# A blocked triangular inverse with its columns stored level by level, two chunks to a product

## The chip, the cores and the metric

The kernel runs on one core of a Trainium2 chip. The metric is the device time of one execution in microseconds (us). TensorE (PE in the rows; PEld is its weight load) multiplies, VectorE (DVE), ScalarE (ACT) and GpSimd (POOL) do the elementwise work, SyncE (SP) issues the transfers.

## The reference

One decoder layer over 1024 positions of width 1024: a projection to all branches, three mixers (gated MLP, gated DeltaNet, stick-breaking attention), a gated sum of them, an output product and a feed-forward part. The change lies in the DeltaNet mixer, whose chunked form is

```
kk = jnp.einsum('bhnid,bhnjd->bhnij', kc, kc)
a_strict = jnp.where(strict, bc[..., :, None] * kk * decay, 0.0)
lhs = a_strict + jnp.eye(c, dtype=f32)
sol = lax.linalg.triangular_solve(lhs, rhs, left_side=True, lower=True, unit_diagonal=True)
u_val, w_kd = sol[..., :dv], sol[..., dv:]
qk = jnp.where(tri, jnp.einsum('bhnid,bhnjd->bhnij', qc, kc) * decay, 0.0)
...
def step(state, inp):
    v_new = u_i - jnp.einsum('bhcd,bhde->bhce', w_i, state)
    o = jnp.einsum('bhcd,bhde->bhce', qd_i, state) + jnp.einsum('bhcj,bhje->bhce', qk_i, v_new)
    state = state * jnp.exp(gl_i)[..., None, None] + jnp.einsum('bhcd,bhce->bhde', kt_i, v_new)
```

There are 4 heads of 128 channels. The kernel works in chunks of 128 positions, so 8 chunks a head, and inverts the 128 by 128 unit triangular matrix of each chunk by itself.

## The kernel before

Nearly all products are the large projections: a weight tile is split into an upper and a lower part, and each step of such a product is three matmuls with 512 moving columns (lines 378 to 380). The DeltaNet mixer is woven into twelve pairs of those projections, 384 such steps in all. A list of numbers, `DN_SLOTS`, says how the steps are spread: behind each small piece of DeltaNet work every engine calls `beside()`, and the class `Beside` gives out as many steps as the number for that place asks for (the sum of the list stands for the 384). The same steps give ScalarE the evictions and upper splits of the projections (`act_beside`) and VectorE the lower splits (`dve_beside`, line 356). These steps are called fillers below. There is no scheduler; each engine's program is written out in order, and semaphores join them.

For each head `i` the small work is a list of stages, `DN_STAGES`. Each stage is done for two groups `g` of four chunks, in the bank `d_bank[g]`; `dn_prod[g]` counts what TensorE has produced there, `dn_taken[g]` what has been taken out, and a stage's products wait for the stage before to be taken. The stages are `gram` (k times k), `qk`, `kT`, `vT`, then the inversion, then `w` and a scan over the eight chunks. In the first stages the number list gives fillers behind each group (2, 3, 1, 2, 1, 2, 1, 5); from then on both groups run back to back and fillers follow the second.

The inversion doubles the solved blocks six times. Level `lev` takes three stages:
- `x`: four products a group (line 1808), the masked matrix `d_B` times the level's 64 low columns, which lie strided in `d_T`; ScalarE copies the result to `d_X`, which is the memory of `d_gB` (line 1312). `d_B` is made by GpSimd with a mask (line 2777).
- `y`: four products (line 1813, at the last level line 1811), the transposed inverse `d_TT` times `d_X`; VectorE subtracts the result from the low columns of `d_T` (line 2289, at the last level line 2286).
- `t`: four transposes (line 1806) and a copy by ScalarE (line 1315) to have `d_TT` again. A first `t0` follows the start that VectorE makes from a mask (lines 2280 and 2281).

At `gram` VectorE multiplies by the decay (line 2269); behind the second group of heads 1 to 3 it also finishes the head before (lines 2243 and 2247), and only then takes `qk` (line 2273). Ahead of the mixers a chain through VectorE and ScalarE makes the decay `bd_g`, which a small product (line 1685) waits for.

Of the kernel before, what the change touches and what calls it, by code (L numbers as in the profile page):

```python
# [57 lines left out]
def hybrid_decoder_layer(nc, xT, w_stream, w_bd, w_spT, cols_in, consts_in, outT):  # L58
# [21 lines left out]
    with top:  # L80
# [16 lines left out]
        bd_egc = sb("bd_egc", [P, 4, NCH])  # L97

# [30 lines left out]
        with scope[0]:  # L129
# [13 lines left out]
            d_T = sb("d_T", [P, NCH, P])  # L143
# [6 lines left out]
            sb("kept_attention", [P, 1944])  # L150
            d_in = [sb(f"d_in{s}", [P, 3 + S]) for s in range(3)]
            d_x.append(sb("d_x2", [P, S]))
        d_X, d_B = d_gB, d_bB
        d_o = d_T[:].rearrange("p n c -> p (n c)")
# [92 lines left out]
        y_bank = [o_bank, c_bank]  # L247

# [27 lines left out]
        dn_tt, dn_b = ([sem(f"{n}{g}") for g in range(2)] for n in ("dn_tt", "dn_b"))  # L276
# [299 lines left out]
        def low_columns(t, lev):  # L576
            return t.rearrange("p (b two i) -> p b two i", two=2, i=2 ** lev)[:, :, 0, :]
# [6 lines left out]
        DN_HEAD = [2, 3, 1, 2, 1, 2, 1, 5] + [0, 2.72] * (NDS - 5) + [0, 1.5] + [1.2] * (2 * NCH) + [5]  # L584
# [200 lines left out]
        def _(sp):  # L785
# [99 lines left out]
            for i in range(4):  # L885
                for b in range(6):
# [13 lines left out]
                    if b == 2 and i == 3:  # L900
                        for g in range(2):
                            sp.wait_ge(dn_tt[g], 4)
                        load_v(0)
# [229 lines left out]
        def _(act):  # L1133
# [157 lines left out]
            exp_ln_tables()  # L1291
            beside()
# [7 lines left out]
            for i in range(4):  # L1300
                nxt = i < 3
                for x, name in enumerate(DN_STAGES):
                    for g in range(2):
                        c = slice(4 * g, 4 * g + 4)
                        p3 = d_bank[g][:].rearrange("p (n c) -> p n c", c=P)
                        if name[0] in "xt" or name == "w":
                            if name == "t0" and i:
                                act.wait_ge(dn_yst, 1 + 16 * i)
                            act.wait_ge(dn_prod[g], dn_use(i, x))
                            dst = d_T if name == "t0" else d_TT if name[0] == "t" else d_wt  # L1310
                            if name[0] == "x":
                                nc.scalar.activation(d_X[:, c, 0:64], d_bank[g][:, 0:256].rearrange("p (n c) -> p n c", c=64),
                                                     ACT.Copy).then_inc(dn_taken[g], 1)
                            else:
                                nc.scalar.activation(dst[:, c, :], p3, ACT.Copy, scale=-1.0 if name == "w" else 1.0).then_inc(dn_taken[g], 1)  # L1315
                        beside()

                for n in range(NCH):
# [16 lines left out]
                    if n == 3:  # L1335
                        act.wait_ge(dn_scan_mm, 16 * i + 8)
                        nc.scalar.activation(d_kb[:, 0:4, :].rearrange("p n c -> p (n c)"), z_bank[1][:], ACT.Square).then_inc(dn_osq, 1)
                        nc.scalar.activation(d_o[:, 0:HALF], z_bank[1][:], ACT.Copy)
# [282 lines left out]
        def _(pe):  # L1621
# [60 lines left out]
            last.then_inc(bd_mm, 1)  # L1682
            pe_block(pe, N_SB - 1, 0, act_hi, act_lo, 0)
# [96 lines left out]
            for i in range(4):  # L1780
                for x, name in enumerate(DN_STAGES):
                    for g in range(2):
# [7 lines left out]
                        if name == "t0":  # L1790
                            pe.wait_ge(dn_tt[g], i + 1)
                        if name[0] == "x":
                            pe.wait_ge(dn_b[g], (N_LEV - 1) * i + int(name[1:]))
                        for m in range(4):
# [10 lines left out]
                            elif name[0] == "t":  # L1805
                                last = nc.tensor.transpose(o, (d_TT if name == "t0" else d_T)[:, n, :], ident)  # L1806
                            elif name[0] == "x":
                                last = nc.tensor.matmul(d_bank[g][:, 64 * m:64 * m + 64], d_B[:, n, :], low_columns(d_T[:, n, :], int(name[1:])),  # L1808
                                                        start=True, stop=True)
                            elif name == f"y{N_LEV - 1}":  # L1810
# [1047 lines left out]
```

## Time and profile before

| | |
|---|---|
| time, median of 3 runs | 1884.52 us (1883.04 to 1884.91) |
| span of the profiled execution | 1883.8 us |
| TensorE busy, weight load busy | 1867.4 us, 1513.9 us |
| VectorE, ScalarE, GpSimd busy | 1107.4, 852.7, 83.5 us |
| mean granted TensorE clock | 0.997 of full speed |

The span runs from the first to the last instruction of one profiled execution, whose own time is given by this span alone; the timed runs have their median 0.7 us above it. Busy time of TensorE overlaps from one matmul to the next, so what an instruction costs is read from the start of one to the start of the next.

### The profile page before, as it was taken

The page shows a single profiled execution, that of the slowest core. Times are in us where ns is not written, and L with a number is a line of the kernel's source. Part 1 is how long each engine was busy: PE and PEld are TensorE (multiplying, and loading weights), DVE is VectorE, ACT ScalarE, POOL GpSimd, SP SyncE. Part 2 cuts the span into 40 slices and gives each one's busy share as a digit, 9 for nine tenths or more (in the row PEclk, how much of TensorE's full clock was granted, in tenths as well). Part 3 has the DMA queues.
Part 4 walks back from the last instruction along what each step waited for, and adds up shares of the span by engine and source line. Part 5 has one row for each costly group of instructions (what it writes and reads, how often), then busy time and mean ns, then how long its engine had stood idle before and what let it go on. Part 6 is the DMA issues. An engine that isn't in the chain of part 4 may idle for free.

```text
span 1883.8 us, 25281 instructions
## 1 busy us (share of the span) xinstructions
PE 1867.4 (99%) x9542; PEld 1513.9 (80%) x9542; DVE 1107.4 (59%) x1621; ACT 852.7 (45%) x1399; POOL 83.5 (4%) x63
## 2 busy tenths in 40 slices
PE   9999999999999999999999999999999999999998
PEld 7887777777888888888788788888888888887786
DVE  6714565675535354341445655578778886666667
ACT  7324565555343353533334334456444355534452
POOL 0000000000212212031000000000000000000000
PEclk9999999999999999999999999999999999999999
DMA  5322221223222132121534444444365668787767
GB/s 194 109 101 102 73 85 67 97 103 118 77 101 90 45 121 70 68 90 69 198 107 169 137 138 145 164 169 165 126 216 176 221 213 275 246 264 243 255 212 252
DMA packets 113351, 276.45 MB, mean 147 GB/s; under 512 B 12432, under 2 KB 12496, under 8 KB 113232
## 3 DMA queue, kind: packets, MB, share of 16 engines
q1 hardware_dynamic: 110928, 270.66, 42.0%
q10 hardware_dynamic: 2304, 4.20, 0.6%
q8 instruction: 75, 1.23, 0.3%
q14 instruction: 44, 0.36, 0.1%
HBM read 196.14 MB, written 78.68 MB: 146 GB/s over the span
## 4 chain that ended last, share of the span: by engine, by line
PE 92%; DVE 3%; DMA 3%; issue 1%; ACT 0%; SPq 0%; DVEq 0%; ACTq 0%
PE gemm L378 11%; PE gemm L380 11%; PE gemm L379 11%; PE gemm L764 3%; PE gemm L765 3%; PE gemm L766 3%; PE z L1942 2%; PE z L1945 2%; PE z L1946 2%; PE dn L1808 2%; PE z L1707 2%; PE gemm L1899 2%; PE dn L1729 2%; PE gemm L1901 2%; PE gemm L1900 2%; PE dn L1813 2%
## 5 line engine op out<-in xcount | busy, mean ns | idle before, releaser
L378 PE MATMUL gemm<-act_hi,w_hi 128*128 128x512 f32 x832 | 352.4, 424 | 0.5 <-issue 0.5
L380 PE MATMUL gemm<-act_hi,w_lo 128*128 128x512 f32 x832 | 327.3, 393 | 0.0
L379 PE MATMUL gemm<-act_lo,w_hi 128*128 128x512 f32 x832 | 325.4, 391 | 0.0
L356 DVE TENSOR_TENSOR w_lo<-w_raw,w_hi 128x1024 fp32r<-128x1024 f32 x114 | 141.6, 1242 | 188.5 <-ACT w_hi L352 163.7
L380 PEld LDWEIGHTS gemm<-act_hi,w_lo 128*128 128x128 f32 x832 | 156.7, 188 | 35.3
L378 PEld LDWEIGHTS gemm<-act_hi,w_hi 128*128 128x128 f32 x832 | 157.5, 189 | 31.0 <-issue 6.7
L379 PEld LDWEIGHTS gemm<-act_lo,w_hi 128*128 128x128 f32 x832 | 157.8, 190 | 28.3 <-issue 3.3
L424 ACT ACTIVATE stage<-gemm,cols 128x512 f32<-128x512 f32 x104 | 71.6, 689 | 217.9 <-PE gemm L380 213.7
L352 ACT ACTIVATE w_hi<-w_raw 128x1024 fp32r<-128x1024 f32 x102 | 107.3, 1052 | 31.4 <-PE gemm L766 15.8
L2130 DVE TENSOR_TENSOR_SCAN a_P<-a_keep,a_P,a_floor 128x512 f32<-128x512 f32 (+3 forms) x96 | 94.0, 1008 | 37.8 <-ACT a_keep L1222 37.4
L2777 POOL TENSOR_TENSOR d_bB<-d_at,consts 128x512 f32<-128x512 f32 x48 | 66.8, 1411 | 785.3 <-DVE d_at L2269 624.0
L764 PE MATMUL gemm<-act_hi,w_hi 128*128 128x512 f32 x256 | 101.1, 395 | 0.5 <-DVE w_lo L356 0.4
L766 PE MATMUL gemm<-act_hi,w_lo 128*128 128x512 f32 x256 | 99.7, 389 | 0.0
L765 PE MATMUL gemm<-act_lo,w_hi 128*128 128x512 f32 x256 | 99.7, 389 | 0.0
L2289 DVE TENSOR_TENSOR d_T<-d_T,dn 128x256 f32<-128x256 f32 x40 | 16.9, 422 | 130.3 <-PE dn L1813 130.3
L1215 ACT ACTIVATE a_b<-z 128x512 f32<-128x512 f32 (+3 forms) x96 | 41.8, 488 | 83.9 <-PE z L1707 83.8
L495 ACT ACTIVATE gate<-gate 128x512 f32<-128x512 f32 x48 | 29.8, 630 | 68.9 <-DMA gate<-projections 68.7
L1315 ACT ACTIVATE d_TT<-dn 128x512 f32<-128x512 f32 x40 | 21.7, 596 | 80.7 <-PE dn L1806 80.6
L764 PEld LDWEIGHTS gemm<-act_hi,w_hi 128*128 128x128 f32 x256 | 48.1, 188 | 12.1 <-DVE w_lo L356 0.8
L765 PEld LDWEIGHTS gemm<-act_lo,w_hi 128*128 128x128 f32 x256 | 48.1, 188 | 10.5 <-issue 0.7
L766 PEld LDWEIGHTS gemm<-act_hi,w_lo 128*128 128x128 f32 x256 | 48.0, 188 | 10.0
L1230 ACT ACTIVATE a_AT<-dn 128x512 f32<-128x512 f32 (+3 forms) x96 | 47.0, 491 | 15.4 <-PE dn L1729 14.8
(470 smaller groups left out, 4184.9 us busy)
## 6 DMA issues: line engine op xcount, KB each, us to landing
w_raw<-w_stream SPq DMA_DIRECT2D x142, 512.0 KB, 4.2
projections<-stage SPq DMA_DIRECT2D x60, 512.0 KB, 2.9
w_raw<-w_stream SPq DMA_DIRECT2D x112, 256.0 KB, 4.3
hidden_quarters<-mixed SPq DMA_DIRECT2D x92, 256.0 KB, 3.8
sum_x<-hidden_quarters SPq DMA_DIRECT2D x50, 256.0 KB, 4.0
gate<-projections SPq DMA_DIRECT2D x48, 256.0 KB, 2.7
f_t<-hidden_quarters SPq DMA_DIRECT2D x44, 256.0 KB, 4.3
d_in<-projections SPq DMA_DIRECT2D x12, 512.0 KB, 6.2
```

The source lines that it names most:

```text
L352: nc.scalar.activation(w_hi[s][:], w_raw[s][:].rearrange("p (k c) -> p k c", k=KT), ACT.Copy).then_inc(hi_ready[s], 1)
L356: nc.vector.tensor_tensor(w_lo[s][:], w_raw[s][:].rearrange("p (k c) -> p k c", k=KT), w_hi[s][:].bitcast(f32), ALU.subtract).then_inc(lo_ ...
L378: nc.tensor.matmul(g_bank[hf][:], w_hi[s][:, k, :], a_hi[:, k, t], start=(k == 0), stop=False)
L379: nc.tensor.matmul(g_bank[hf][:], w_hi[s][:, k, :], a_lo[:, k, t], start=False, stop=False)
L380: last = nc.tensor.matmul(g_bank[hf][:], w_lo[s][:, k, :], a_hi[:, k, t], start=False, stop=(k == KT - 1))
L424: nc.scalar.activation(stage[s][:, HALF * hf:HALF * hf + HALF], g_bank[hf][:], func, bias=cols[:, ds(V_BIN + 2 * (n + shift) + s, 1)]).the ...
L764: nc.tensor.matmul(g_bank[s][:], w_hi[s][:, k, :], a_hi[:, k, t], start=(k == 0), stop=False)
L765: nc.tensor.matmul(g_bank[s][:], w_hi[s][:, k, :], a_lo[:, k, t], start=False, stop=False)
L766: last = nc.tensor.matmul(g_bank[s][:], w_lo[s][:, k, :], a_hi[:, k, t], start=False, stop=(k == KT - 1))
L1230: nc.scalar.activation(a_AT[u][X % 2][:, 0:n], d_bank[u][:, 0:n], ACT.Copy).then_inc(at_read, 1)
L2130: nc.vector.tensor_tensor_scan(run[:, off:off + n][:, ::-1], a_keep[Y % 4][:, 0:n][:, ::-1], floor[:, ::-1], run[:, off + n:off + n + 1], ...
L2777: nc.gpsimd.tensor_tensor(d_B[:, c, :], d_at[:, c, :], consts[:, None, C_LEV + lev, :].broadcast_to([P, 4, P]), ALU.mult).then_inc(dn_b[g], 1)
```

## The change

The inverse lives in two buffers used in turn. In each, the columns of four chunks that a level solves next (low) lie together in the first 256 columns, the others (high) in the last 256. One `x` product then serves two chunks with 128 columns: the high columns of two chunks are the weights, and the entries in which one chunk's rows meet the other chunk's are removed by a mask, `same_block`, which VectorE multiplies in as it takes the product out. The high columns are also transposed in the same stage, so that `y` is two products a group and the `t` stages go; one `turn` at the end transposes the finished inverse. GpSimd now copies columns instead of masking. The start is made at `gram`, and the masks are made once, from transposes of the old ones, ahead of the decay chain.

```diff
+            d_T = [rstd0[:].rearrange("p (n c) -> p n c", c=P), sb("d_T1", [P, NCH, P])[:]]
+            d_X = sb("d_X", [P, 4, P])
...
+        x_bank = [z_bank[0], o_bank]
...
-        DN_STAGES = ["gram", "qk", "kT", "vT", "t0"]
+        DN_STAGES = ["gram", "qk", "kT", "vT"]
         for lev in range(1, N_LEV):
-            DN_STAGES += [f"x{lev}", f"y{lev}"] + ([f"t{lev}"] if lev < N_LEV - 1 else [])
-        DN_STAGES += ["w"]
+            DN_STAGES += [f"x{lev}", f"y{lev}"]
+        DN_STAGES += ["turn", "w"]
...
+        def halves(lev, g):
+
+            t = whole(d_T[lev % 2], slice(4 * g, 4 * g + 4))
+            return t[:, 0:256], t[:, 256:512]
...
+        def high_weights(lev, g):
+            return d_B[:, 512 * (lev % 2) + 256 * g:512 * (lev % 2) + 256 * g + 256]
...
-        DN_HEAD = [2, 3, 1, 2, 1, 2, 1, 5] + [0, 2.72] * (NDS - 5) + [0, 1.5] + [1.2] * (2 * NCH) + [5]
+        DN_HEAD = [2, 3, 1, 2, 1, 2, 1, 5] + [0, 3.2] * (NDS - 5) + [0, 1.5] + [1.5] * (2 * NCH) + [5]
...
+                        if name[0] == "x":
+                            lev = int(name[1:])
+                            act.wait_ge(*((dn_taken[g], 1 + dn_use(i, x - 1)) if lev > 1 else (dn_x[g], N_LEV * i + 1)))
+                            nc.scalar.activation(next_order(lev, g, 1), as_next(halves(lev, g)[1], lev), ACT.Copy)
...
+                        if name[0] == "x":
+                            nc.scalar.activation(d_TT[:, 2 * g:2 * g + 2, :], p3[:, 0:2, :], ACT.Copy).then_inc(dn_taken[g], 1)
...
+            for v in range(N_LEV - 1):
+                last = nc.tensor.transpose(z_bank[0][:, P * v:P * v + P] if v < 4 else z_bank[1][:, P * (v - 2):P * (v - 2) + P],
+                                           consts[:, C_LEV + v, :], ident)
...
+                        for j in range(2 if name[0] in "xy" else 0):
+                            q, o = 2 * g + j, d_bank[g][:, P * j:P * j + P]
+                            if name[0] == "x":
+                                lev, of = int(name[1:]), slice(P * j, P * j + P)
+                                low, high = halves(lev, g)
+                                nc.tensor.transpose(o, high[:, of], ident)
+                                last = nc.tensor.matmul(x_bank[g][:, of], high_weights(lev, g)[:, of], low[:, of],
+                                                        start=True, stop=True)
+                            else:
+                                last = nc.tensor.matmul(o, d_TT[:, q, :], d_X[:, q, :], start=True, stop=True)
...
                         if name == "gram":
+                            for m in range(4):
+                                n = 4 * g + m
+                                nc.vector.scalar_tensor_tensor(d_TT[:, n, :], p3[:, m, :], bd_sub[:, i, n:n + 1], below_pair, ALU.mult, ALU.mult)
                             nc.vector.tensor_tensor(d_at[:, c, :], p3, d_at[:, c, :], ALU.mult).then_inc(dn_taken[g], 1)
+                            dve.wait_ge(dn_taken[g], 1 + dn_use(i, x))
+                            first, below = whole(d_T[1], c), whole(d_TT, c)
+                            for r in range(2):
+                                out = first[:, 256 * r:256 * r + 256].rearrange("p (m h i) -> p m h i", m=4, i=2)
...
+                                last = nc.vector.tensor_tensor(out, part, one, ALU.add)
+                            last.then_inc(dn_x[g], 1)
...
-                            chained(nc.vector.tensor_tensor(d_TT[:, c, :], d_at[:, c, :], mask(consts[:, C_LEV, :]), ALU.mult))
-                            nc.vector.scalar_tensor_tensor(d_TT[:, c, :], d_TT[:, c, :], -1.0, mask(ident), ALU.mult, ALU.add).then_inc(dn_tt[g], 1)
+                        if name[0] == "x":
+                            nc.vector.tensor_tensor(d_X[:, 2 * g:2 * g + 2, :], x_bank[g][:, 0:256].rearrange("p (n c) -> p n c", c=P), mask(same_block[int(name[1:])], 2), ALU.mult).then_inc(dn_x[g], 1)
                         if name[0] == "y":
...
+                            nc.vector.tensor_tensor(next_order(lev, g, 0), as_next(halves(lev, g)[0], lev), as_next(d_bank[g][:, 0:256], lev),
+                                                    ALU.subtract).then_inc(dn_taken[g], 1)
...
-                        nc.gpsimd.tensor_tensor(d_B[:, c, :], d_at[:, c, :], consts[:, None, C_LEV + lev, :].broadcast_to([P, 4, P]),
-                                                ALU.mult).then_inc(dn_b[g], 1)
+                        nc.gpsimd.tensor_copy(high_weights(lev, g).rearrange("p (b i) -> p b i", i=2 ** lev),
+                                              split_columns(whole(d_at, c), lev, 1)).then_inc(dn_b[g], 1)
```

The order of TensorE's program before, in head 0 from the transposes behind one level to the `y` products of the next (`consts` holds the identity; a run `x8` is both groups; `d_gB` is `d_X`):

```order
L1806 MATMUL dn<-consts,d_T 128x128 x8
L378 MATMUL gemm<-act_hi,w_hi 128x512
L379 MATMUL gemm<-act_lo,w_hi 128x512
L380 MATMUL gemm<-act_hi,w_lo 128x512
...
L1808 MATMUL dn<-d_T,d_bB 128x64 x8
...
L1813 MATMUL dn<-d_gB,d_TT 128x64 x8
```

The same place now, from the `x` products of level 1 to the first of level 2 (`z` and `attn_out` are the two banks of `x_bank`; the four rows left out behind the second alternate in the same way; `rstd` is the memory of one of the two buffers of the inverse):

```order
L1839 MATMUL dn<-consts,d_T 128x128
L1840 MATMUL z<-d_T,d_bB 128x128
...
L1839 MATMUL dn<-consts,d_T 128x128
L1840 MATMUL attn_out<-d_T,d_bB 128x128
L385 MATMUL gemm<-act_hi,w_hi 128x512
...
L1843 MATMUL dn<-d_X,d_TT 128x128 x4
...
L1839 MATMUL dn<-consts,rstd 128x128
```

A level is two stages instead of three. Eight transposes and sixteen 64-column products became four transposes and eight 128-column products; transposes and products alternate in `x`.

VectorE's program before, in head 0 from the `gram` stage to the start of the inverse:

```order
L2223 SCALAR_TENSOR_TENSOR d_q<-d_x,d_r 128x1024
L2269 TENSOR_TENSOR d_at<-dn,d_at 128x512
L356 TENSOR_TENSOR w_lo<-w_raw,w_hi 128x1024
L2269 TENSOR_TENSOR d_at<-dn,d_at 128x512
L2273 TENSOR_TENSOR d_qk<-dn,d_dt 128x512 x2
L2275 TENSOR_TENSOR d_kb<-dn,bd_egc 128x512
L2276 TENSOR_TENSOR d_kt<-dn,d_tail 128x512
...
L2278 TENSOR_TENSOR d_vb<-dn,bd_beta 128x512
L2280 TENSOR_TENSOR d_TT<-d_at,consts 128x512
L2281 SCALAR_TENSOR_TENSOR d_TT<-d_TT,consts 128x512
```

The same place now, with the line numbers of the changed kernel (2324 and 2332 are the new start of the inverse):

```order
L2274 SCALAR_TENSOR_TENSOR d_q<-d_x,d_r 128x1024
L2324 SCALAR_TENSOR_TENSOR d_TT<-dn,bd_sub,consts 128x128 x4
L2325 TENSOR_TENSOR d_at<-dn,d_at 128x512
L2332 TENSOR_TENSOR d_T<-d_TT,consts 128x256 x2
L363 TENSOR_TENSOR w_lo<-w_raw,w_hi 128x1024
L2324 SCALAR_TENSOR_TENSOR d_TT<-dn,bd_sub,consts 128x128 x4
L2325 TENSOR_TENSOR d_at<-dn,d_at 128x512
L2332 TENSOR_TENSOR d_T<-d_TT,consts 128x256 x2
L2337 TENSOR_TENSOR d_qk<-dn,d_dt 128x512 x2
L2339 TENSOR_TENSOR d_kb<-dn,bd_egc 128x512
...
L2342 TENSOR_TENSOR d_vb<-dn,bd_beta 128x512 x2
```

Four small operations stand ahead of each group's `d_at` and two behind it, in front of `qk`; the four operations behind `vT` are gone.

## Rows read from the trace of the kernel before

**Rows 1.** The page: the span, the busy time, and the chain that ended last.

```profile
span 1883.8 us, 25281 instructions
...
PE 1867.4 (99%) x9542; PEld 1513.9 (80%) x9542; DVE 1107.4 (59%) x1621; ACT 852.7 (45%) x1399; POOL 83.5 (4%) x63
...
PE 92%; DVE 3%; DMA 3%; issue 1%; ACT 0%; SPq 0%; DVEq 0%; ACTq 0%
```

**Rows 2.** TensorE's waits: line, releaser, us in total, times, longest.

```profile
PE cumsum L1833 <- DVE d_vn L2296: 0.8, 1, 0.8
```

**Rows 3.** The DeltaNet stretch: us, then busy us (instructions) by engine, granted clock, DMA.

```profile
449.50:913.00 463.50, 462.07 (x2755) 391.64 (x2755) 191.97 (x275) 188.78 (x280) 80.68 (x56) 1.00 0.25 86
```

**Rows 4.** Groups of TensorE there: instructions, busy us and mean ns; idle time before.

```profile
L1808 PE MATMUL dn<-d_T,d_bB 128*128 128x64 f32 x384 | 45.4, 271 | 0.0
L1813 PE MATMUL dn<-d_gB,d_TT 128*128 128x64 f32 x320 | 37.8, 271 | 0.0
```

**Rows 5.** The same window for line 1806 alone: TensorE, weight load, clock, DMA.

```profile
449.50:913.00 463.50, 24.85 (x192) 22.43 (x192) 1.00 0.25 86
```

**Rows 6.** Timeline of TensorE, transposes and x: start us, us, instruction.

```profile
620.66 1.04 PE L1806 MATMUL dn<-consts,d_T 128*128 128x128 f32 x8
621.45 0.47 PE L378 MATMUL gemm<-act_hi,w_hi 128*128 128x512 f32 x1
621.77 0.39 PE L379 MATMUL gemm<-act_lo,w_hi 128*128 128x512 f32 x1
622.00 0.40 PE L380 MATMUL gemm<-act_hi,w_lo 128*128 128x512 f32 x1
...
623.62 1.89 PE L1808 MATMUL dn<-d_T,d_bB 128*128 128x64 f32 x16
625.32 0.48 PE L378 MATMUL gemm<-act_hi,w_hi 128*128 128x512 f32 x1
```

**Rows 7.** Timeline of TensorE, head 0, the last y stage and w.

```profile
545.78 1.15 PE L1811 MATMUL dn<-d_TT,d_gB 128*64 128x64 f32 x16
546.86 0.51 PE L378 MATMUL gemm<-act_hi,w_hi 128*128 128x512 f32 x1
...
549.04 1.95 PE L1815 MATMUL dn<-d_TT,d_kb 128*128 128x128 f32 x16
550.74 0.48 PE L378 MATMUL gemm<-act_hi,w_hi 128*128 128x512 f32 x1
```

**Rows 8.** Timeline of VectorE, head 1, gram to qk, with the idle time before.

```profile
586.79 0.69 DVE L2269 TENSOR_TENSOR d_at<-dn,d_at 128x512 f32<-128x512 f32 x1 [1.52 <-PE dn L1798]
...
590.81 0.68 DVE L2273 TENSOR_TENSOR d_qk<-dn,d_dt 128x512 f32<-128x512 f32 x1
```

**Rows 9.** Timeline of TensorE, the kT stage of head 1.

```profile
592.50 0.60 PE L1802 MATMUL dn<-consts,d_x 128*128 128x128 f32 x4
```

**Rows 10.** Timeline of VectorE, head 0, the first gram eviction.

```profile
476.18 0.68 DVE L2269 TENSOR_TENSOR d_at<-dn,d_at 128x512 f32<-128x512 f32 x1
```

**Rows 11.** Timeline of TensorE, head 0, the two groups of qk.

```profile
477.10 1.05 PE L1800 MATMUL dn<-d_q,d_x 128*128 128x128 f32 x8
...
478.69 1.12 PE L1800 MATMUL dn<-d_q,d_x 128*128 128x128 f32 x8
```

**Rows 12.** Timeline of VectorE, head 3, the second gram eviction.

```profile
806.73 0.69 DVE L2269 TENSOR_TENSOR d_at<-dn,d_at 128x512 f32<-128x512 f32 x1 [0.51 <-PE dn L1798]
```

**Rows 13.** Groups of VectorE in the DeltaNet stretch, nearest to the new operations.

```profile
L2289 DVE TENSOR_TENSOR d_T<-d_T,dn 128x256 f32<-128x256 f32 x40 | 16.9, 422 | 130.3 <-PE dn L1813 130.3
...
L2303 DVE SCALAR_TENSOR_TENSOR d_S<-d_S,d_last,z 128x128 f32<-128x128 f32 x24 | 8.3, 348 | 22.9 <-PE z L1835 22.9
```

**Rows 14.** Timeline ahead of the mixers: bd_g is made, and used.

```profile
137.65 0.19 DVE L2085 SCALAR_TENSOR_TENSOR bd_g<-bt 128x32 f32<-128x32 f32 x1
...
145.38 0.30 PE L1685 MATMUL z<-bd_g,consts 128*128 128x32 f32 x2
```

**Rows 15.** A window behind the small products of line 1680, with granted clock.

```profile
131.80:135.00 3.20, 3.20 (x8) 2.52 (x9) 0.63 (x3) 2.73 (x4) 0.00 (x0) 0.50 0.96 370
```

More of the change, by code:

```diff
@@ L97, in hybrid_decoder_layer @@
         bd_egc = sb("bd_egc", [P, 4, NCH])
+        bd_sub = sb("bd_sub", [P, 4, NCH])
+        same_block = [None] + [consts[:, C_LEV + lev - 1, :] for lev in range(1, N_LEV)]
+        below_pair = consts[:, C_LEV + N_LEV - 1, :]
         early = ExitStack()
@@ L275, in hybrid_decoder_layer @@
         dn_eg, dn_min = sem("dn_eg"), sem("dn_min")
-        dn_tt, dn_b = ([sem(f"{n}{g}") for g in range(2)] for n in ("dn_tt", "dn_b"))
+        dn_x, dn_b = ([sem(f"{n}{g}") for g in range(2)] for n in ("dn_x", "dn_b"))
+        lev_turned, lev_made, LMADE0, dn_sub = ones_set, cols_loaded, 16, x_root
         dn_scan_mm, dn_scan_ev = sem("dn_scan_mm"), sem("dn_scan_ev")
@@ L1291, in _ @@
             exp_ln_tables()
+            nc.scalar.activation(bd_sub[:], bd_g[:], ACT.Exp).then_inc(dn_sub, 1)
             beside()
@@ L1804, in _ @@
                                 last = nc.tensor.transpose(o, chunk(d_x[2], n), ident)
[L1805 to L1810, printed above, removed]
-                                last = nc.tensor.matmul(d_bank[g][0:64, 64 * m:64 * m + 64], d_X[:, n, 0:64], d_TT[:, n, 64:P], start=True, stop=True)
-                            elif name[0] == "y":
-                                last = nc.tensor.matmul(d_bank[g][:, 64 * m:64 * m + 64], d_TT[:, n, :], d_X[:, n, 0:64], start=True, stop=True)
+                            elif name == "turn":
+                                last = nc.tensor.transpose(o, d_T[N_LEV % 2][:, n, :], ident)
                             else:
@@ L2072, in _ @@
                 split_lo(dve, N_SB - 1, s)
+            dve.wait_ge(lev_turned, 3)
+            nc.vector.tensor_scalar(below_pair, z_bank[0][:, 0:P], -1.0, None, ALU.mult).then_inc(lev_made, 1)
+            for v, o, turned_at in ((0, 4, z_bank[0][:, 0:4 * P]), (4, 2, z_bank[1][:, 2 * P:4 * P])):
+                t = consts[:, C_LEV + v:C_LEV + v + o, :]
+                nc.vector.tensor_tensor(t, t, turned_at.rearrange("p (n c) -> p n c", c=P), ALU.add).then_inc(lev_made, 1)
+            for lev in range(1, N_LEV):
+                dve.wait_ge(lev_made, LMADE0 + 2 + lev)
+                nc.vector.tensor_tensor(same_block[lev], same_block[lev], same_block[lev - 1] if lev > 1 else ident, ALU.add).then_inc(lev_made, 1)
             dve.wait_ge(bd_mm, 3)
@@ L2250, in _ @@
             limited(0)
+            dve.wait_ge(dn_sub, 3)
+            chained(nc.vector.tensor_tensor(bd_sub[:], bd_sub[:], bd_beta[:], ALU.mult))
             beside()
```

63 lines of the change are left out of this document (34 added, 29 removed).

## The prediction

> **What bounds the kernel now.** I read the page first. TensorE is busy 1867.4 of 1883.8 us, and 92% of the chain that ended last is its own [rows 1]. So the time is the sum of what TensorE's instructions cost, plus what the others make it wait. The reader is to see next that it hardly waits: of the list of its waits a single one lies in the DeltaNet stretch, 0.8 us for line 1833 [rows 2], and in that window TensorE is busy 462.07 of 463.50 us at a granted clock of 1.00, VectorE 191.97 and ScalarE 188.78 [rows 3]. The fillers, 384 steps of three products, are the same before and after; they are only spread differently. Two things can move the time: what the small products cost TensorE, and whether the new work on the other engines leaves it waiting.
>
> Busy time misleads here, since instructions overlap: the 384 instructions of line 1808 sum to 45.4 us with a mean of 271 ns [rows 4], but sixteen of them, from their first start to the next filler, take 625.32 - 623.62 = 1.70 us [rows 6], 106 ns each. I therefore cost by starts.
>
> **What the stages cost.** A product of this kind is two instructions, so eight are sixteen rows.
> - A `t` stage, eight transposes: 621.45 - 620.66 = 0.79 us. The filler behind it takes 0.32 us to the next start (621.45 to 621.77) where a regular one takes 0.23 (621.77 to 622.00), so a change back to fillers costs 0.09 [rows 6]. Together 0.88.
> - An `x` or `y` stage, eight products with 64 columns: 1.70 [rows 6], with the 0.09 1.79.
> - The last `y`, whose weights have 64 columns: 546.86 - 545.78 = 1.08 [rows 7], with the 0.09 1.17.
> - Eight products with 128 columns, the `w` stage: 550.74 - 549.04 = 1.70 [rows 7]. This is the row on which the forecast turns: twice the columns cost nothing more, while half the weight columns cost a third less. The price hangs on the weights, not on what is moved.
>
> Before: 192 transposes [rows 5] are 24 stages, 21.1 us; 384 instructions of line 1808 are 24 stages, 43.0; 320 of line 1813 are 20 stages, 35.8 [rows 4]; four last `y` stages 4.7. Sum 104.6 us.
>
> Now: 24 `x` stages of four transposes and four products, 0.79/2 + 1.70/2 + 0.09 = 1.335 each, 32.0; 24 `y` stages of four products, 0.85 + 0.09 = 0.94, 22.6; four `turn` stages of eight transposes, 3.5. Sum 58.1. **Saved on TensorE: 46.5 us.** Transposes and products alternate inside `x`; no row shows such a change directly. I take nothing for it, since each instruction is priced by its own weights; the upper bound is the 0.09 at each of the seven changes in 24 stages, 15 us.
>
> The Trainium skill, "TensorE: Matmul & The Clock Gate", Part 2: What happens when you issue a matmul, says of the streaming step that throughput is purely N cycles for N moving columns. By it a product of two chunks would cost twice a product of one; the sum would be that of the third rival below, about 1884. The equal 1.70 us of the 64- and 128-column stages speak against its use here. The same section says of the weight load that its time goes with the column count of the weights, which the last `y` agrees with (1.08 against 1.70 us).
>
> **The masks made ahead.** Six transposes are 6/8 of 0.79, 0.6 us. They follow a place where the granted clock is down to 0.50 [rows 15], that is 1.2 GHz, so up to 1.2; I take 0.7. VectorE's nine new operations there stand ahead of the chain that makes `bd_g`. At 0.35 us each [rows 13] they are 3.2 us; `bd_g` is ready at 137.65 + 0.19 and used at 145.38 [rows 14], 7.5 us of cover. Cost nothing; without that cover, 3.2.
>
> **The start of the inverse at gram.** This is where I expect new waits. Per group VectorE gets four operations of 128 elements and two of 256. The nearest rows are 0.348 and 0.422 us [rows 13]; back to back an operation starts about 0.09 before the one ahead ends, so I take 0.26 and 0.33, with 0.08 for the wait in between: 1.04 ahead of `d_at`, 0.74 behind it, 1.78 a group.
> - Head 1: VectorE idled 1.52 us ahead of the second `gram` [rows 8], so the first 1.78 shifts it by 0.26 and the second adds 1.78: all behind is 2.04 later. `qk`, taken at 590.81 for 0.68 [rows 8], is then out at 593.53; the `kT` products that need the bank stood at 592.50 [rows 9]. Late by 1.0 us. Head 2 repeats the pattern: 1.0.
> - Head 3: only 0.51 idle [rows 12], so 1.27 + 1.78 = 3.05 later; with the lead of head 1 (592.50 - 590.81 = 1.69) late by 3.05 + 0.68 - 1.69 = 2.0.
> - Head 0: VectorE reaches `gram` only at 476.18 [rows 10]. `d_at` is out 1.04 + 0.69 later, 477.91, while `qk` stood at 477.10 [rows 11]: 0.8 late. Behind it come 0.65 of additions, a lower split of 1024 elements (1.2 at twice the 0.60 between overlapping starts of a 512-element operation) and the second group (1.73), so out at 481.5; `qk` of group 1, moved from 478.69 to 479.5 [rows 11], waits 2.0 more.
>
> Sum 6.8 us. Ends: if four small operations cost no more than one of 512 elements (0.6), about 4; if they cost their full row and the additions twice theirs (1.4 + 1.7 a group), about 16. I stay near the rows. The removed work behind `vT` gives nothing back, since nothing waited there.
>
> **The rest at nothing.** In a level, `x` is followed by 3.2 weights of fillers, about 2.26 us (the list sums to 375 for 384 steps of three times 0.23); ScalarE's copy and VectorE's masking run side by side, 0.42 each [rows 13], and the first group has the second's products as cover too. ScalarE's copy of the high columns is ahead of its other copy but needed a level later. GpSimd copies half of what it multiplied, up to two levels ahead. The output store is now waited for in the scan, long after it is issued; SyncE's wait in head 3 moves from the old start to `vT`, just ahead of it.
>
> **Sum.** -46.5 + 0.7 + 6.8 = -39.0 us against the span of 1883.8 gives 1844.8; the median of the runs stands 0.7 above that span, so 1845.5.
>
> **The rivals.**
> 1. *Changes between transposes and products cost.* All 15 us of the bound: 1860. For it: the 0.09 behind every group. Against: it is equal behind transposes and products, so it looks like the large filler's own weights.
> 2. *The waits lower the clock.* In head 0 TensorE would stand 2.8 us within 5. Where it did little work before, the granted clock fell to 0.50, and eight products took 3.2 us there, 0.40 each instead of 0.23 [rows 15]. Twelve fillers at that price lose 2 us; in four heads 8 us: about 1853. Against: 1.00 throughout this stretch before [rows 3].
> 3. *Products cost by moved columns.* The columns of all products are the same before and after; what goes is 64 transposes, 6.3 us, and 20 changes back to fillers, 1.8. Less 7.5 of new costs: about 1884, no change. Against: [rows 6, 7].
> 4. *Slower: the chain of a level becomes the bound.* Two hand-overs a level, 48 in all; the gain is gone when each makes TensorE wait 0.8 us on average, that is when ScalarE or VectorE answer 2.26 + 0.8 = 3.1 us after the products, where the operation itself takes 0.42. An eviction and an upper split ahead of the copy can do that at times, hardly at each. At 1.2 us of wait: about 1903.
> 5. *No wait at gram*, since small operations overlap better: 1839 to 1842.
>
> **How the numbers follow.** The forecast, with the ends of the gram term (1842.5 to 1855), 0.72; first rival 0.07, second 0.08, third 0.03, fourth 0.04, fifth 0.06. The range reaches from the fifth to the first, 1839 to 1860. A measurement of this kernel tells about 0.2%, 4 us, from no change. Faster: 0.72 + 0.07 + 0.08 + 0.06 = 0.93; same 0.03; slower 0.04.
>
> **What would show it.** Right: four `y` products, 128 columns, in some 0.85 us; an `x` stage in some 1.25; the DeltaNet stretch shorter by about 39 us, everything else as it was; new waits of TensorE for `gram` and `qk` evictions, some 7 us in all, none of note inside the levels. Wrong: a `y` stage near 1.70, gaps between a transpose and a product in `x`, a granted clock below 1.00 in the stretch, or waits on the `x` copies.

## The result, and the profile after

The changed kernel takes 1863.04 us (median of 4 runs, 1860.65 to 1865.45), the kernel before beside it 1883.78 (4 runs, 1882.09 to 1884.91): a ratio of 0.9894, 95% interval 0.9882 to 0.9906 (ratios here are estimated from all runs and need not be those of the two medians). It is faster by about 20 us where 38 were forecast, and lies above the range. The page of the profiled execution after, against [rows 1]:

```profile
span 1863.7 us, 24534 instructions
...
PE 1836.7 (99%) x9100; PEld 1470.9 (79%) x9100; DVE 1137.2 (61%) x1711; ACT 845.8 (45%) x1408; POOL 40.0 (2%) x63
...
PE 87%; DVE 6%; DMA 4%; issue 1%; ACT 1%; SPq 0%; DVEq 0%; ACTq 0%
```

TensorE lost 442 instructions and still bounds the kernel, but VectorE's share of the chain doubled. Why it did shows in TensorE's waits (line, releaser, us in total, times, longest), where [rows 2] had a single one in the DeltaNet stretch:

```profile
PE dn L1852 <- DVE d_qk L2337: 7.9, 4, 2.7
...
PE dn L1850 <- DVE d_at L2325: 2.6, 2, 1.9
```

The levels themselves went as forecast. This is TensorE's timeline after, an `x` stage of four transposes (L1839) and four two-chunk products (L1840) and a `y` stage of four products (L1843), each with the filler behind it; compare [rows 6, 7]:

```profile
494.77 0.27 PE L1839 MATMUL dn<-consts,d_T 128*128 128x128 f32 x1
494.88 0.39 PE L1840 MATMUL z<-d_T,d_bB 128*128 128x128 f32 x2
495.10 0.27 PE L1839 MATMUL dn<-consts,d_T 128*128 128x128 f32 x1
...
496.02 0.48 PE L385 MATMUL gemm<-act_hi,w_hi 128*128 128x512 f32 x1
...
498.85 1.05 PE L1843 MATMUL dn<-d_X,d_TT 128*128 128x128 f32 x8
499.66 0.47 PE L385 MATMUL gemm<-act_hi,w_hi 128*128 128x512 f32 x1
```

The `x` stage takes 496.02 - 494.77 = 1.25 us and the `y` stage 0.81. A transpose and a product alternate at 0.11 and 0.22 us, with no price for the change between them.

To find where the other 19 us went, I cut the span at the first start of each stage's first TensorE line (us; the last row ends at the start of the last large matmul, ahead of the final normalization; the kernels of later columns are told of below). The Strassen products are seven products of blocks in place of eight, in rounds:

| stretch | before | after | pad_before | sub_inside | finish_later | both |
|---|---|---|---|---|---|---|
| ahead of attention | 157.2 | 159.6 | 158.5 | 159.1 | 160.6 | 158.1 |
| attention | 305.6 | 306.0 | 305.5 | 306.0 | 306.0 | 306.0 |
| DeltaNet | 465.8 | 432.0 | 466.1 | 429.7 | 418.8 | 418.2 |
| shared gate | 85.0 | 84.9 | 85.0 | 85.0 | 84.9 | 85.1 |
| branches | 133.6 | 136.4 | 136.0 | 133.4 | 136.4 | 133.5 |
| output, first half of feed-forward | 178.8 | 178.8 | 178.8 | 178.8 | 178.8 | 178.9 |
| Strassen products | 230.4 | 234.7 | 234.1 | 231.1 | 234.1 | 230.6 |
| last chunks | 312.5 | 316.5 | 312.8 | 315.5 | 315.8 | 313.1 |

DeltaNet gave 33.8 us and not 39. And three stages that the change does not touch became 2.7, 4.3 and 4.0 us longer. In profiles of the kernel before with edits that do not concern them, the last row moves between 308.7 and 312.5 and the first between 154.6 and 158.5, so single entries of these two say little. Part of it is the clock: behind the small products of line 1680 the granted clock between 127 and 140 us was 0.74 on average in pad_mixed (157.7 us ahead of attention) and 1.00 in pad_q (154.6).

**The late VectorE.** This is VectorE in head 1 after, against [rows 8]:

```profile
580.34 0.68 DVE L2325 TENSOR_TENSOR d_at<-dn,d_at 128x512 f32<-128x512 f32 x1
581.05 0.99 DVE L2332 TENSOR_TENSOR d_T<-d_TT,consts 128x256 f32<-128x256 f32 x2
581.96 2.29 DVE L2294 SCALAR_TENSOR_TENSOR d_out<-d_out,cols,d_wt 128x1024 f32<-128x1024 f32 x1
584.29 2.18 DVE L2298 TENSOR_TENSOR d_out<-d_out,d_z 128x1024 f32<-128x1024 f32 x1
586.39 0.68 DVE L2337 TENSOR_TENSOR d_qk<-dn,d_dt 128x512 f32<-128x512 f32 x1
```

The two operations of `finish_head` (L2294 and L2298) stand between the gram step and `qk`, as before. This is GpSimd at that time:

```profile
581.87 1.31 POOL L2843 TENSOR_TENSOR d_q<-d_q,d_eg 128x512 f32<-128x512 f32 x1
583.46 1.93 POOL L2843 TENSOR_TENSOR d_q<-d_q,d_eg 128x512 f32<-128x512 f32 x1 [0.29 <-PE dn L1850]
585.34 1.73 POOL L2836 COPY d_bB<-d_at 128x256 f32<-128x256 f32 x2
```

GpSimd worked there before too, but it started second:

```profile
587.39 1.28 DVE L2243 SCALAR_TENSOR_TENSOR d_T<-d_T,cols,d_wt 128x1024 f32<-128x1024 f32 x1
587.56 2.25 POOL L2777 TENSOR_TENSOR d_bB<-d_at,consts 128x512 f32<-128x512 f32 x1 [0.94 <-DVE d_at L2269]
```

Then VectorE's operation took 1.28 us and GpSimd's 2.25, which by itself takes 1.27 (the same operation on the other group, at 585.35). Now GpSimd starts at 581.87, 0.09 us ahead of VectorE's operation, and that one takes 2.29. The groups of VectorE after, over the stretch (busy us, mean ns), show the longer mean; before, the first operation of `finish_head` took 1296 ns on average, and the second had 1943 already:

```profile
L2294 DVE SCALAR_TENSOR_TENSOR d_out<-d_out,cols,d_wt 128x1024 f32<-128x1024 f32 x4 | 8.2, 2045 | 1.1 <-ACT d_wt L1301 1.1
L2332 DVE TENSOR_TENSOR d_T<-d_TT,consts 128x256 f32<-128x256 f32 x16 | 7.9, 532 | 0.3
```

Behind `qk` TensorE's `kT` products stand and wait, and what they leave behind is a slower clock. TensorE's timeline after in head 1, against [rows 9], and then windows around it (us, busy us of PE, PEld, DVE, ACT, POOL, granted clock, DMA share, GB/s):

```profile
587.13 0.66 PE L1852 MATMUL dn<-consts,d_x 128*128 128x128 f32 x4 [2.38 <-DVE d_qk L2337]
...
588.86 1.11 PE L1852 MATMUL dn<-consts,d_x 128*128 128x128 f32 x4 [0.38 <-DVE d_qk L2337]
589.63 0.77 PE L385 MATMUL gemm<-act_hi,w_hi 128*128 128x512 f32 x1
590.20 0.63 PE L386 MATMUL gemm<-act_lo,w_hi 128*128 128x512 f32 x1
590.63 0.63 PE L387 MATMUL gemm<-act_hi,w_lo 128*128 128x512 f32 x1
```

```profile
584.00:588.00 4.00, 1.61 (x10) 1.11 (x9) 3.97 (x4) 0.00 (x0) 3.07 (x3) 1.00 0.18 71
588.00:590.00 2.00, 1.62 (x8) 1.19 (x7) 2.00 (x4) 0.00 (x0) 0.00 (x0) 0.66 1.00 317
590.00:592.00 2.00, 2.00 (x6) 1.51 (x6) 1.29 (x3) 0.60 (x2) 0.00 (x0) 0.50 0.81 328
592.00:594.00 2.00, 2.00 (x14) 1.70 (x13) 0.70 (x2) 0.42 (x2) 0.00 (x0) 0.99 0.00 0
```

In four microseconds TensorE is busy 1.61; then the granted clock is 0.50, that is 1.2 GHz, and fillers start 0.43 us apart (590.20 to 590.63) where 0.23 is regular.

### The profile page after: what moved, and what is told of

Same layout as the page of the kernel before. It is cut to its first block, busy times and chain, and to the rows that moved or that the text cites. A ratio compares the mean times of both kernels' runs of the same rounds, so it can differ in the third digit from the quotient of the medians.

```text
span 1863.7 us, 24534 instructions
## 1 busy us (share of the span) xinstructions
PE 1836.7 (99%) x9100; PEld 1470.9 (79%) x9100; DVE 1137.2 (61%) x1711; ACT 845.8 (45%) x1408; POOL 40.0 (2%) x63
## 4 chain that ended last, share of the span: by engine, by line
PE 87%; DVE 6%; DMA 4%; issue 1%; ACT 1%; SPq 0%; DVEq 0%; ACTq 0%
PE gemm L385 11%; PE gemm L387 11%; PE gemm L386 11%; PE gemm L793 3%; PE gemm L794 3%; PE gemm L795 3%; DMA w_raw<-w_stream 2%; PE z L1985 2%; PE z L1745 2%; PE z L1989 2%; PE z L1988 2%; PE gemm L1942 2%; PE gemm L1944 2%; PE gemm L1943 2%; PE dn L1767 2%
## 5 line engine op out<-in xcount | busy, mean ns | idle before, releaser
L387 PEld LDWEIGHTS gemm<-act_hi,w_lo 128*128 128x128 f32 x832 | 157.2, 189 | 35.2
L385 PEld LDWEIGHTS gemm<-act_hi,w_hi 128*128 128x128 f32 x832 | 158.1, 190 | 31.9 <-issue 6.7
L794 PEld LDWEIGHTS gemm<-act_lo,w_hi 128*128 128x128 f32 x256 | 48.1, 188 | 10.5 <-issue 0.7
L2645 DVE TENSOR_TENSOR w_lo<-w_raw,w_hi 128x512 fp32r<-128x512 f32 x48 | 32.8, 686 | 28.8 <-ACT w_hi L1534 28.7
L1251 ACT ACTIVATE a_keep<-a_b 128x512 f32<-128x512 f32 (+3 forms) x96 | 50.1, 525 | 0.0
L2191 DVE TENSOR_TENSOR a_A<-a_b,a_P 128x512 f32<-128x512 f32 (+3 forms) x96 | 48.1, 543 | 0.0
```

Source lines behind the costliest of these rows:

```text
L385: nc.tensor.matmul(g_bank[hf][:], w_hi[s][:, k, :], a_hi[:, k, t], start=(k == 0), stop=False)
L387: last = nc.tensor.matmul(g_bank[hf][:], w_lo[s][:, k, :], a_hi[:, k, t], start=False, stop=(k == KT - 1))
L794: nc.tensor.matmul(g_bank[s][:], w_hi[s][:, k, :], a_lo[:, k, t], start=False, stop=False)
L1251: nc.scalar.activation(a_keep[Y % 4][:, 0:n], a_b[Y % 4][:, 0:n], ACT.Identity, scale=-1.0, bias=1.0).then_inc(keep_ready, 1)
L2191: nc.vector.tensor_tensor(a_A[Y % 4][:, 0:n], a_b[Y % 4][:, 0:n], a_P[u][p % 2][:, off + 1:off + n + 1], ALU.mult).then_inc(a_raw if newes ...
```

## The experiments

Theory: three causes. Small products are priced by their weights (as forecast). VectorE is late in heads 1 to 3 because `finish_head` stands ahead of `qk`. And the new tile `bd_sub`, 128 bytes a partition at the top level, moves every tile that is allocated later, which makes large products elsewhere slower. The rivals stand in each expectation.

**pad_before**: the kernel before, with only an unused tile in that place.

```
         bd_egc = sb("bd_egc", [P, 4, NCH])
+        sb("pad", [P, 4, NCH])
```

> The kernel before, with nothing but a tile of 32 elements a partition (128 bytes) added behind bd_egc, which nothing reads or writes: it moves every tile allocated later by 128 bytes, as the new tile bd_sub does in the changed kernel. Theory A (the move of the tiles makes the large products slower): the fillers' pitch goes from about 0.227 to 0.231 us in the late stretches, and the time rises by 9 to 13 us, to about 1894. Rival B (the late stretches of the changed kernel are slower because the work reaches them with the engines and transfers in another phase): no change, 1884 within 3 us.

Measured: 1894.5 us against 1883.53, ratio 1.0056 (1.0039 to 1.0073). A tile that nobody touches costs 11 us. Branches and Strassen products grow as after the change; in the last chunks the time from start to start grows (below), though the entry of the table does not show it.

**sub_inside**: the changed kernel, `bd_sub` moved into the DeltaNet scope in place of a part of the kept space.

```
-        bd_sub = sb("bd_sub", [P, 4, NCH])
...
-            sb("kept_attention", [P, 408])
+            bd_sub = sb("bd_sub", [P, 4, NCH])
+            sb("kept_attention", [P, 376])
```

> The changed kernel with bd_sub allocated inside the DeltaNet scope out of memory that is kept free there, so that all other tiles lie where they lay before the change. Theory A (address): the stretch behind the DeltaNet part returns to 955 us from 966, the earlier part gives 1 to 2 us too, and the time falls to 1850 to 1853. Rival B (phase): no change, 1863 within 3 us.

Measured: 1854.2, ratio to before 0.9835 (0.9818 to 0.9851); 8.8 us less than the changed kernel and a little above the 1850 to 1853 expected. Branches and Strassen products are back to 133.4 and 231.1.

**finish_later**: the changed kernel, `finish_head` moved from behind the gram step to behind `vT`.

```
-                            if g and i:
-                                finish_head(i - 1)
                         elif name == "qk":
...
                         elif name == "vT":
...
+                            if g and i:
+                                finish_head(i - 1)
```

> The changed kernel with the two operations that finish the head before moved from behind gram to behind vT on VectorE. Theory C (VectorE reaches the qk evictions late because of the new work at gram, and the waits for them let the granted clock fall as well): the 7.9 us of waits at kT in heads 1 to 3 all but vanish, the slow fillers behind them too, the wait of 2.6 us in head 0 stays; the time falls by 9 to 11 us, to about 1853. Rival D (the waits come back at the next stage, x1 or y1, since VectorE is then late there): within 3 us of 1863.

Measured: 1850.87, ratio 0.9819 (0.9803 to 0.9835), 12.2 less than the changed kernel. The waits for `qk` are gone; this is TensorE's list for the DeltaNet stretch, and the group of the first finishing operation on VectorE:

```profile
PE dn L1850 <- DVE d_at L2325: 2.6, 2, 1.9
```

```profile
L2294 DVE SCALAR_TENSOR_TENSOR d_out<-d_out,cols,d_wt 128x1024 f32<-128x1024 f32 x4 | 5.1, 1278 | 1.1 <-ACT d_wt L1301 1.1
```

Here GpSimd does nothing beside it, and the operation takes 1278 ns again. Two windows over the whole stretch, of the changed kernel and of this one, tell waiting and slowness apart (columns as above):

```profile
465.20:897.20 432.00, 421.29 (x2311) 352.17 (x2310) 221.35 (x354) 180.17 (x286) 39.54 (x57) 0.99 0.29 102
```

```profile
466.60:885.40 418.80, 415.93 (x2311) 348.92 (x2310) 215.37 (x354) 179.57 (x286) 35.30 (x57) 1.00 0.29 105
```

The same 2311 instructions cost TensorE 5.4 us more where it had to wait, and the waits themselves were 7.9: the 13.2 us between the two stretches. In the changed kernel the granted clock stood at 0.50 for 10.2 us behind the waits of heads 1 to 3, which at half the speed is 5.1 of the 5.4; in finish_later it stayed at 1.00. In sub_inside the same waits, 7.9 us in all, lowered it in heads 1 and 3 only: behind the 2.39 us of head 2 it stayed at 1.00, and the stretch is 2.3 us shorter than in the changed kernel.

**wide_x**: the kernel before, its `x` products moving all 128 columns of `d_T` and not 64; ScalarE takes the needed half.

```
-    ...matmul(d_bank[g][:, 64 * m:64 * m + 64], d_B[:, n, :], low_columns(d_T[:, n, :], int(name[1:])), ...
+    ...matmul(o, d_B[:, n, :], d_T[:, n, :], start=True, stop=True)
```

> The kernel before with x products that move all 128 columns of a chunk instead of the 64 low ones; ScalarE takes out the low ones. Twice the moved columns in 24 stages, nothing else. My pricing (a small product costs what its weights cost, not what it moves): an x stage stays at 1.70 us and the time within 3 us of 1884. Rival (the price goes with the moved columns): an x stage goes to 3.4 us at most and the time rises by up to 41 us; with half of it hidden by the weight load by some 20 us.

Measured: 1882.74 against 1883.53, ratio 0.9995 (0.9985 to 1.0004). The group of TensorE, against the 64 columns of [rows 4]:

```profile
L1810 PE MATMUL dn<-d_T,d_bB 128*128 128x128 f32 x384 | 46.7, 275 | 0.0
```

Twice the moved columns are free here. The Trainium skill's sentence that throughput is purely N cycles ("TensorE: Matmul & The Clock Gate", Part 2: What happens when you issue a matmul) does not give the price of these two-instruction products; its remark that the weight load goes with the weights' column count fits them (1.70 us with 128 weight columns, 1.08 with 64 [rows 7]).

**both** has the edits of sub_inside and finish_later; **best** also moves the additions of the first level (L2332) behind `vT`, ahead of `finish_head`:

```
                             dve.wait_ge(dn_taken[g], 1 + dn_use(i, x))
-                            first, below = whole(d_T[1], c), whole(d_TT, c)
-                            ...
-                            last.then_inc(dn_x[g], 1)
                         elif name == "qk":
...
                         elif name == "vT":
...
+                            first, below = whole(d_T[1], c), whole(d_TT, c)
+                            ...
+                            last.then_inc(dn_x[g], 1)
                             if g and i:
                                 finish_head(i - 1)
```

> The changed kernel with both edits that helped alone: bd_sub inside the DeltaNet stage in place of 32 elements of the kept space (alone 1854.2), and finish_head of the head before moved from behind the gram step to behind vT (alone 1850.9). Theory: the two have different causes, moved addresses of the tiles that the large products run beside, and VectorE being late at the kT step, so the gains add: 1854.2 + 1850.9 - 1863.0 = 1842.0, within 1.5. Rival: both gains come out of one wait (the late VectorE lowers the clock, whatever starts the lateness), so the second adds little: 1849 to 1851.

> As both, and the two additions per group that make the first level (L2332) moved from behind the gram step to behind vT, ahead of finish_head. Theory: the 2.6 us that TensorE waits in head 0 for the gram step's evictions stand behind additions of 0.98 us a group, which nothing needs before x1; without them about 2.0 of the 2.6 go: 1840, or 2 below both. Rival: the additions, now late on VectorE's queue, are what x1's first transpositions wait for, about 1 us in each of four heads: 1844 to 1846, with a wait of TensorE at L1808's successor released by L2332.

Measured: both 1840.09 against 1882.75, ratio 0.9775 (0.9761 to 0.9789); best 1840.63, ratio 0.9772 (0.9759 to 0.9785). The two gains add, as two causes should: 1842.0 by the sum, 1.9 above what was measured. The last step is worth nothing that can be told; of TensorE's waits in the stretch these are left, where `both` has 2.6 us for `d_at`:

```profile
PE dn L1850 <- DVE d_at L2325: 1.7, 2, 1.0
PE dn L1843 <- DVE d_X L2344: 0.4, 1, 0.4
```

So neither its 2 us nor the rival's loss came.

**pad256_before, pad512_before, sub_256**: the pad of pad_before with 256 and 512 bytes (`[P, 8, NCH]`, `[P, 16, NCH]`), and the changed kernel with 128 more unused bytes behind `bd_sub`.

> The kernel before with an unused tile of 256 bytes a partition behind bd_egc, where 128 bytes cost 10.9 us (1883.5 to 1894.5). Three readings of what the cost hangs on: any move out of the old places costs it (1894); it goes with the position within 256 bytes (1883.5, as without a pad); or it goes with a longer period or with single pairs of tiles, and then another value comes out, between 1880 and 1900, which the pitch of the large products shows by product.

> The same with 512 bytes a partition. Any move costs: 1894. Position within 256 or within 512 bytes: 1883.5. With 256 bytes at 1894 and this at 1883.5 the position within 512 bytes would be what counts.

> The changed kernel with a second unused tile of 128 bytes behind bd_sub, so that all later tiles move by 256 bytes and not by 128. If the position of the later tiles within 256 bytes is the whole of the address term, this gives what bd_sub inside the DeltaNet stage gave: 1854, within 1.5. If the gain of that run came from where bd_sub itself lies, 1863.

Measured: 1883.14 and 1882.3 against 1882.75 (ratios 1.0003, 0.9994 to 1.0013, and 1.0002, 0.9993 to 1.0011); sub_256 1850.03 against 1882.91, ratio 0.983 (0.9814 to 0.9846). That is 13.0 us less than the changed kernel and 4.2 below sub_inside, where 1854 within 1.5 was expected; the intervals of the two ratios overlap, and in the profiles the difference lies in the first and the last stretch (155.7 and 311.6 us against 159.1 and 315.5). So it is the position within 256 bytes, not the move, and not where `bd_sub` lies. Only moves by 128, 256 and 512 bytes were run.

**pad_mixed, pad_quarters, pad_q, pad_s, pad_st**: the kernel before, with single groups of tiles of the last stages 128 bytes off and, but for pad_quarters, what follows them brought back to its place within 256 bytes by a second pad. In these stages the `act` and `q` tiles (`q` for quarters) hold the moved operands, the `w` tiles weights and the `s` tiles sums of weights, each in an upper part `_hi` and a lower part `_lo`; the `s_t` tiles are work space. For pad_q:

```
+                sb("pad", [P, 4, NCH])
                 q_hi = [sb(f"q_hi{j}", ...
                 q_lo = [sb(f"q_lo{j}", ...
+                sb("pad_back", [P, 4, NCH])
                 s_hi = sb("s_hi", [P, 12, P], f32r)
...
+                sb("pad_1", [P, 4, NCH])
+                sb("pad_2", [P, 4, NCH])
                 sb("kept_quarters", [P, 24, HALF])
```

pad_quarters has the first of these four pads, and one pad ahead of `kept_quarters`.

> The kernel before with 128 unused bytes ahead of mixed and 128 more behind f_t: mixed, sum_sq, sum_x1, c_sq and f_t, which ScalarE, VectorE and the transfers write and read, move by 128 bytes in the stages behind the branches; the quarters and the weight sums that TensorE reads there (q_hi, q_lo, s_hi, s_lo) move by 256, which cost nothing. If TensorE is slowed by what others move to and from displaced tiles: the Strassen stage's products take 0.2303 to 0.2333 each in the five that ran slow, as with the 128-byte pad ahead of everything, 3.7 us in that stage, and the kernel 1886 to 1890. If its own operands must be displaced: 1882.7, and 0.2267.

> The kernel before with 128 unused bytes ahead of the quarters: q_hi, q_lo, s_hi, s_lo and s_t move by 128 bytes, mixed and f_t not. If TensorE's own operands are what counts, the products that read the quarters or the weight sums (all but the first two) take 0.23 each and the kernel 1885 to 1890. If it is what others move to and from mixed and f_t: 1882.7, and 0.2267.

> The kernel before with 128 unused bytes ahead of q_hi and 128 more ahead of s_hi: of the tiles that pad_quarters moved, only the quarters q_hi and q_lo, which TensorE reads in products 5, 7 and 4 and nobody writes in this stage, lie 128 bytes off. If TensorE's own reads from displaced tiles are slowed: products 5 and 4 take 0.231 to 0.233 each, 2, 6 and 3 stay at 0.2267. If it is what ScalarE and VectorE write into s_hi, s_lo or s_t: all at 0.2267.

> The kernel before with 128 unused bytes ahead of s_hi and 128 more ahead of s_t: only s_hi and s_lo lie off, weights of products 6, 7 and 3, which ScalarE and VectorE write. TensorE's own reads: 6 and 3 slow (0.233), 2, 4 and 5 at 0.2267. What ScalarE and VectorE write: 2, 3, 4, 5 and 6 slow as in pad_quarters.

> The kernel before with 128 unused bytes ahead of s_t: only the two work tiles of the weight sums lie off, which TensorE never reads. TensorE's own reads: all products at 0.2267. What VectorE and ScalarE write and read there: 2, 3, 4, 5 and 6 at 0.230 to 0.233, as in pad_quarters.

Measured: pad_mixed 1884.56 (ratio 1.0008, 0.9998 to 1.0018), pad_quarters 1890.11 (1.0039, 1.0025 to 1.0053), both against 1882.91; of the other three there is one execution each, 1886.89, 1889.39 and 1882.56 beside 1885.09, so they are read from the trace alone. Seven products follow one another in each round of the Strassen stage, in the order 1, 4, 3, 2, 6, 5, 7, each of twelve large matmuls. These are windows of one round of pad_q for TensorE alone, each from the first start of a product to the first start of the next (us, busy us, granted clock, DMA share, GB/s):

```profile
1395.51:1398.24 2.73, 2.73 (x13) 1.00 0.42 119
1398.24:1401.04 2.80, 2.80 (x14) 1.00 0.93 339
1401.04:1403.77 2.73, 2.73 (x13) 1.00 0.91 237
1403.77:1406.49 2.72, 2.72 (x13) 1.00 1.03 389
1406.49:1409.21 2.72, 2.72 (x13) 1.00 0.70 259
1409.21:1412.00 2.79, 2.79 (x13) 1.00 0.23 90
1412.00:1414.80 2.80, 2.80 (x13) 1.00 0.02 8
```

The slow ones are the second, sixth and seventh, products 4, 5 and 7: those that read `q_hi` and `q_lo`. The granted clock is 1.00 in all, and the transfers do not matter (a DMA share of 0.93 in one slow product, 0.02 in another, 1.03 in a fast one). The same for pad_quarters, where the quarters and the weight sums both lie off:

```profile
1399.53:1402.26 2.73, 2.73 (x14) 1.00 0.41 131
1402.26:1405.05 2.79, 2.79 (x13) 1.00 0.92 321
...
1413.41:1416.18 2.77, 2.77 (x13) 1.00 0.23 89
1416.18:1418.91 2.73, 2.73 (x14) 1.00 0.03 11
```

Product 7, which takes both its operands from displaced tiles, is at full speed here. The mean over the third to the tenth of twelve rounds, us between starts of matmuls (a product's time by twelve), with what each product reads:

| product: weights, moved | before | pad_q | pad_s | pad_quarters |
|---|---|---|---|---|
| 1: w, act | 0.2267 | 0.2279 | 0.2293 | 0.2270 |
| 2: w, act | 0.2267 | 0.2267 | 0.2298 | 0.2304 |
| 6: s, act | 0.2267 | 0.2267 | 0.2329 | 0.2330 |
| 3: s, act | 0.2267 | 0.2279 | 0.2330 | 0.2331 |
| 4: w, q | 0.2267 | 0.2326 | 0.2272 | 0.2326 |
| 5: w, q | 0.2267 | 0.2326 | 0.2298 | 0.2313 |
| 7: s, q | 0.2267 | 0.2333 | 0.2330 | 0.2271 |

In pad_mixed and pad_st all seven stand at 0.2267. So the second reading of pad_mixed's expectation held: it is TensorE's own reads. A product is slowed by some 2 to 3% when its weights and its moved operand lie 128 bytes apart within 256, and not when both have moved alike. Products 1, 2, 3 and 5 also lose a part in some columns where their own operands lie together (0.2279 to 0.2304); each of these follows a slow product. For 2 and 5 in pad_s the expectation had 0.2267, so that run alone would not exclude what ScalarE and VectorE write into the displaced tiles; in pad_q nobody writes the displaced tiles in this stage, and products 1 and 3 lose a part there as well. In pad_s the first seven gaps between starts in product 2 are 0.224 to 0.236 us and the next four 0.227, so the loss is carried over from the product before. Why it lingers, and which of the two reads waits for the other, is open.

The stages of the changed kernel fit this. The output product and the first half of the feed-forward part read only `w` and `act`, both allocated ahead of the new tile, and take 178.8 or 178.9 us in every column. Ahead of attention 288 matmuls move `pre_hi` or `pre_lo`, which are allocated behind it: from start to start they take 0.2324 us on average in the changed kernel and pad_before, and 0.2268 in the kernel before, sub_inside and sub_256 (gaps of more than 0.26 us left out), 1.6 us in all. The float32 products of 512 columns with the weights `ones` (L1771 in the kernel before), whose operands move apart as well, stay at 0.429.

## Why the prediction was wrong

The sum forecast -39.0 us; the spans differ by -20.1. By its own terms:

- **Saved on TensorE, 46.5.** Right: busy time in the stretch fell from 464.7 to 415.9 us in finish_later, where almost nothing waits: 48.8. The `x` stage came out at 1.25 and `y` at 0.81, as priced; the first and third rivals are refuted by these rows and by wide_x, the fourth by the list of waits, which has none inside the levels, the fifth by the 10.5 us of waits that came.
- **The rest at nothing**, and "everything else as it was". This is the step that failed. It looked at what engines do and not at where tiles lie. `bd_sub` shifts later tiles by 128 bytes, while the weight and activation tiles ahead of it stay. Branches and Strassen stage grew by 2.7 and 4.3 us. In the last chunks the 576 matmuls that move `q` or `y` tiles, which lie behind the new one, went from 0.2267 to 0.2333 us between starts, 3.8 us, and the 768 that move `act` stayed at 0.227 (gaps of more than 0.26 us left out). pad_before puts the whole at 11.0, sub_inside at 8.8 and sub_256 at 13.0.
- **The start of the inverse at gram, 6.8.** Mis-sized: 10.5 us of waits, 9.7 more than the 0.8 of [rows 2]. Head 0 came as forecast, 2.6 against 2.8. Heads 1 to 3 were to be 1.0, 1.0 and 2.0 and are 2.8, 2.4 and 2.7, 7.9 in all. The additions start 0.46 us apart (532 ns each) and not 0.33, and the first operation of `finish_head`, which I moved along at its old price of 1.3 us, takes 2.29 where GpSimd starts ahead of it. The Trainium skill, "SBUF — State Buffer", section SBUF: two separate sides, says that a VectorE operation with two SBUF inputs and a GpSimd operation that reads SBUF exclude each other, and that the one that starts first keeps the shared ports for its whole length. The trace agrees: VectorE first, 1.28 us, GpSimd first, 2.29, and 1278 ns with GpSimd idle. I had not put the two engines' times side by side. The same section says that on the engines' side only that pair causes contention and TensorE never waits on anyone; products that lose 3% by where their own operands lie are a case that it does not foresee.
- **The second rival, a lower clock.** It came in part and in other heads: 5.4 us in heads 1 to 3, from granted clocks of 0.50 behind waits of over 2 us; in head 0, where I expected it, the clock stayed at 1.00. I gave it 0.08 and 8 us, apart from the waits; since larger waits brought it, the two belonged in one case. The length of a wait does not settle it alone, as head 2 of sub_inside shows.
- **The masks ahead, 0.7.** The stretch ahead of attention is 2.4 us longer in these two profiles, but moves by more than that between kernels that differ in nothing there. Of the 2.4, 1.6 belong to the displaced `pre_hi` and `pre_lo`, that is to the step that failed; what the masks cost is not settled.

Put together: -48.8 + 9.7 + 5.4 = -33.7 in the DeltaNet stretch (measured -33.8), 11.0 in the three later stages, 2.8 ahead of DeltaNet: -19.9. The first of these sums closes almost by itself, since the 48.8 and the 5.4 are differences of the same busy times; the later stages have pad_before, sub_inside and sub_256 beside them. With both faults mended the same change gives 1840.09, 42.7 us below the kernel before, more than was forecast.

## What to carry to other kernels

A new tile is a change to every tile allocated behind it: where a product's time matters, keep the weights and the moved operands at like positions within 256 bytes (put small tiles last, or round them up to 256; of the positions between, only 128 bytes apart was run here), and test a suspect with an unused pad in the kernel before. When an operation is pushed to a later time, price it by what runs beside it there and which of the two starts first, and not by its old row. And a wait of a few microseconds on TensorE costs its length and then can cost, at half the clock, more than half as much again (7.9 and 5.4 us here).

## What the runs showed of the hardware

Large matmuls of 512 columns (`float32r` in the kernel) start 0.2267 us apart, and mostly 0.2326 to 0.2333 where weights and moved operand lie 128 bytes apart within 256, at a granted clock of 1.00 and DMA shares from 0.02 to 1.03. A small float32 product is two instructions of 106 ns each with 128 weight columns, whether it moves 64 or 128 columns. A transpose and such a product alternate without a price. A VectorE operation of 1024 elements with two SBUF inputs takes 1.28 us when it starts ahead of GpSimd's multiplication and 2.29 when it starts 0.09 us behind it.
